# Top-k over 16 tokens with eight heads a pass, gathers behind the indices alone, and token rows turned ahead of the query product

### What does this kernel compute?

```python
PEER_HEADS = 8; PEER_N_KEYS = 128; PEER_TOPK = 16; PEER_D_KEY = 128      # D = 1024

def peer_ffn(xm, wq, keys, u_tab, v_tab):
    ...
    q = (xc @ wq).reshape(PEER_CHUNK, PEER_HEADS, PEER_D_KEY)
    s1 = jnp.einsum('chd,hkd->chk', q[..., :half], keys[:, 0])
    s2 = jnp.einsum('chd,hkd->chk', q[..., half:], keys[:, 1])
    v1, i1 = lax.top_k(s1, PEER_TOPK)
    v2, i2 = lax.top_k(s2, PEER_TOPK)
    cand = (v1[..., :, None] + v2[..., None, :]).reshape(PEER_CHUNK, PEER_HEADS, n_cand)
    cid = (i1[..., :, None] * PEER_N_KEYS + i2[..., None, :]).reshape(...)
    top, pos = lax.top_k(cand, PEER_TOPK)
    eid = jnp.take_along_axis(cid, pos, axis=-1).reshape(PEER_CHUNK, PEER_HEADS * PEER_TOPK)
    g = jax.nn.softmax(top, axis=-1)
    u = jnp.take(u_tab, eid, axis=0)
    a = jax.nn.gelu(jnp.einsum('cd,ced->ce', xc, u), approximate=False)
    coef = g * a
    return jnp.einsum('ce,ced->cd', coef, jnp.take(v_tab, eid, axis=0))
```

### What was edited?

A top-k pass now holds 16 tokens with all eight heads: partition `q * 32 + s * 16 + t` has token `t` of head `2 * q + s`. The key scores of two heads go to the same 32 rows, the two products adding up, with zeros in `qT` where the other head stands, so `qT` is zeroed at the start and has a place for each group of tokens. Layer 0 has three groups, from the tokens 0, 16 and 18, layer 1 two. Selection, one-hots and reduction work on one set, half as wide. `by_token` brings the result to one column for each token: it multiplies with a mask of two columns, transposes in blocks of 32, and adds the two halves. The first pass of a layer runs alone, as before; the others run in ten parts between dot products, and each has its own exponential on ScalarE. A semaphore `indexed` tells GpSimd that a group's indices are there, ahead of the gates (`picked`). The transposes of `xf` to token rows, and their split in two, stand ahead of the query product.

```diff
-TOPK_PARTS = 13
-SECOND_EXP = 8
+TOPK_PARTS = 10
+EXP_AFTER = 5
 FIRST = (0, NT)
 COUNT = (NT, TOK)
 
 
+GROUP_AT = ((0, GT, NT - GT), (0, GT))
+GROUP_0 = (0, len(GROUP_AT[0]))
+N_GROUPS = sum(len(at_) for at_ in GROUP_AT)
...
+def group_of(layer, t):
+
+    k = min(t // GT, len(GROUP_AT[layer]) - 1)
+    return GROUP_0[layer] + k, t - GROUP_AT[layer][k]
...
+        qT = sb("qT", [P, HEADS, len(GROUP_AT[0]), TOK])
...
+        ghalf = sb("ghalf", [P, HALVES])
+        expert = sb("expert", [P, TOPK])
+        wide = sb("wide", [P, 2, HALVES, TOPK])
+        gateT = sb("gateT", [P, N_GROUPS, GT])
+        index = sb("index", [P, N_GROUPS, GT], U32)
...
+            ch.inc(g.memset(qT[:], 0.0))
...
-                    batch, col = (0, t) if layer == 0 and t < TOK else (1, t - 2) if layer == 0 else (2, t)
-                    if col == 0 or (batch == 1 and t == TOK):
-
-                        e.wait_ge(S["picked"], batch + 1)
+                    group, col = group_of(layer, t)
+
+                    e.wait_ge(S["indexed"], group + 1)
...
-                linear(f"wq{layer}", 1, xf, n)
-                turn_rows((1, 6)[layer], y_rows, 4, strips_of(n))
                 for c in range(NC):
                     ins = nc.tensor.transpose(PS[0:n, 6 + c // 4, c % 4 * P:(c % 4 + 1) * P], xf[:, c, 0:n], ident)
                 ins.then_inc(S["rows_out"], 1)
-
-            def key_scores(batch, first):
-                for st in range(HSETS):
-                    for hq_ in range(HG):
-                        h = st * HG + hq_
-                        for half in range(2):
-                            lo = half * 64
-                            ins = mm(PS[hq_ * TOK:(hq_ + 1) * TOK, half, st * KEYS:(st + 1) * KEYS],
-                                     qT[lo:lo + 64, h, first:first + TOK], keys[lo:lo + 64, h, :], start=True, stop=True)
-                ins.then_inc(S["key_scores"], 1)
+                linear(f"wq{layer}", 1, xf, n)
+                turn_rows((1, 6)[layer], y_rows, 4, strips_of(n))
+
+            def key_scores(layer, k):
+
+                group = GROUP_0[layer] + k
+                for half in range(2):
+                    if half:
+
+                        e.wait_ge(S["half_scores"], group + 1)
+                    lo = half * 64
+                    for q in range(HEADS // 2):
+                        for s in range(2):
+                            h = 2 * q + s
+                            ins = mm(PS[q * TOK:(q + 1) * TOK, k % 2, half * KEYS:(half + 1) * KEYS], qT[lo:lo + 64, h, k, :],
+                                     keys[lo:lo + 64, h, :], start=s == 0, stop=s == 1)
+                    ins.then_inc(S["key_scores" if half else "half_scores"], 1)
...
-            key_scores(0, 0)
+            for k in range(2):
+                key_scores(0, k)
...
-            key_scores(1, 2)
+            key_scores(0, 2)
...
-            key_scores(2, 0)
+            for k in range(2):
+                key_scores(1, k)
...
+                e.wait_ge(S["rows_out"], layer + 1)
+                act(x_rows[0:n, :], PS[0:n, 6:8, :].rearrange("p b t -> p (b t)"), ACT.Copy).then_inc(S["x_high"], 1)
                 e.wait_ge(S["ring_used"], through(f"wq{layer}"))
                 copy_strips(1, n)
                 e.wait_ge(S["rows_turned"], (2, 7)[layer])
-                act(by_half(qT[:, :, 0:n], strips_of(n)), turned(4, n, strips_of(n)), ACT.Copy).then_inc(S["qT"], 1)
-                e.wait_ge(S["rows_out"], layer + 1)
-                act(x_rows[0:n, :], PS[0:n, 6:8, :].rearrange("p b t -> p (b t)"), ACT.Copy).then_inc(S["x_high"], 1)
+
+                strips = strips_of(n)
+                for s in range(2):
+                    heads = turned(4, n, strips)[:, :, s::2, :]
+                    to = qT[:].rearrange("p (h i) g t -> p h i g t", h=strips)[:, :, s::2, :, s * GT:(s + 1) * GT]
+                    if strips == 4:
+                        ins = act(to[:, :, 0, 0:HALVES, :], heads[:, :, 0, :].rearrange("p h (g t) -> p h g t", t=GT), ACT.Copy)
+                    else:
+                        for k, first in enumerate(GROUP_AT[layer]):
+                            ins = act(to[:, :, :, k, :], heads[:, :, :, first:first + GT], ACT.Copy)
+                ins.then_inc(S["qT"], 1)
...
-                if t == SECOND_EXP:
-                    gate_exp(1)
+                if t % GT == EXP_AFTER and t // GT < len(GROUP_AT[0]) - 1:
+                    gate_exp(t // GT + 1)
...
-            gate_exp(2)
+            gate_exp(GROUP_0[1])
             act(warm[:, 6:7], eps[:], ACT.Gelu)
             for t in range(TOK):
+                if t == EXP_AFTER:
+                    gate_exp(GROUP_0[1] + 1)
...
-            def topk_keys(half, st):
-                s = PS[:, half, st * KEYS:(st + 1) * KEYS]
-                lo, hi = sel_v[:, half, st, 0:8], sel_v[:, half, st, 8:16]
+            def topk_keys(k, half):
+                s = PS[:, k % 2, half * KEYS:(half + 1) * KEYS]
+                lo, hi = sel_v[:, half, 0:8], sel_v[:, half, 8:16]
                 ch(v_.max(lo, s))
-                ch.inc(v_.max_index(sel_i[:, half, st, 0:8], lo, s))
+                ch.inc(v_.max_index(sel_i[:, half, 0:8], lo, s))
                 ch(v_.match_replace(rep[:, 0:KEYS], lo, s, NEG))
                 ch(v_.max(hi, rep[:, 0:KEYS]))
-                ch(v_.max_index(sel_i[:, half, st, 8:16], hi, rep[:, 0:KEYS]))
-
-            def topk_pairs(st):
-                ch(tt(cand.rearrange("p (a b) -> p a b", a=TOPK), sel_v[:, 0, st, :].unsqueeze(2).broadcast_to([P, TOPK, TOPK]),
-                      sel_v[:, 1, st, :].unsqueeze(1).broadcast_to([P, TOPK, TOPK]), ALU.add))
-                ps = pos[:, st * TOPK:(st + 1) * TOPK]
-                ch(v_.max(top[:, st, 0:8], cand))
-                ch.inc(v_.max_index(ps[:, 0:8], top[:, st, 0:8], cand))
-                ch(v_.match_replace(rep, top[:, st, 0:8], cand, NEG))
-                ch(v_.max(top[:, st, 8:16], rep))
-                ch(v_.max_index(ps[:, 8:16], top[:, st, 8:16], rep))
-
-            n_picks = HSETS * TOPK
+                ch(v_.max_index(sel_i[:, half, 8:16], hi, rep[:, 0:KEYS]))
 
             def one_hot(half):
 
-                ch(tt(eq[half], dig[:, half, :].unsqueeze(2).broadcast_to([P, n_picks, TOPK]),
-                      iota[:].unsqueeze(1).broadcast_to([P, n_picks, TOPK]), ALU.is_equal))
-                e4 = eq[half].rearrange("p (s k) a -> p s k a", s=HSETS)
-                ch(tt(e4, e4, sel_f[:, half].unsqueeze(2).broadcast_to([P, HSETS, TOPK, TOPK]), ALU.mult))
-
-            def topk_part(batch, part):
-
-                if part < 4:
+                ch(tt(eq[half], dig[:, half, :].unsqueeze(2).broadcast_to([P, TOPK, TOPK]),
+                      iota[:].unsqueeze(1).broadcast_to([P, TOPK, TOPK]), ALU.is_equal))
+                ch(tt(eq[half], eq[half], sel_f[:, half].unsqueeze(1).broadcast_to([P, TOPK, TOPK]), ALU.mult))
+
+            def by_token(to, k, values, halves):
+
+                ch(tt(wide[:, k], values.unsqueeze(1).broadcast_to([P, HALVES, TOPK]),
+                      halves.unsqueeze(2).broadcast_to([P, HALVES, TOPK]), ALU.mult))
+                flat = wide[:, k].rearrange("p s t -> p (s t)")
+                ch(v_.transpose(wide[:, 1 - k].rearrange("p s t -> p (s t)"), flat))
+                return tt(to, wide[:, 1 - k, 0, :], wide[:, 1 - k, 1, :], ALU.add)
+
+            def topk_part(layer, k, part):
+
+                group = GROUP_0[layer] + k
+                if part < 2:
                     if part == 0:
-                        e.wait_ge(S["key_scores"], batch + 1)
-                    topk_keys(part // 2, part % 2)
-                    if part == 3:
+                        e.wait_ge(S["key_scores"], group + 1)
+                    topk_keys(k, part)
+                    if part == 1:
                         e.nop().then_inc(S["topk_read"], 1)
-                elif part < 6:
-                    topk_pairs(part - 4)
-                elif part == 6:
-                    tt(gate[:], top[:], top[:, :, 0:1].broadcast_to([P, HSETS, TOPK]), ALU.subtract).then_inc(S["gate_d"], 1)
+                elif part == 2:
+                    ch(tt(cand.rearrange("p (a b) -> p a b", a=TOPK), sel_v[:, 0, :].unsqueeze(2).broadcast_to([P, TOPK, TOPK]),
+                          sel_v[:, 1, :].unsqueeze(1).broadcast_to([P, TOPK, TOPK]), ALU.add))
+                    ch(v_.max(top[:, 0:8], cand))
+                    ch.inc(v_.max_index(pos[:, 0:8], top[:, 0:8], cand))
+                    ch(v_.match_replace(rep, top[:, 0:8], cand, NEG))
+                elif part == 3:
+                    ch(v_.max(top[:, 8:16], rep))
+                    tt(gate[:], top[:], top[:, 0:1].broadcast_to([P, TOPK]), ALU.subtract).then_inc(S["gate_d"], 1)
+                    ch(v_.max_index(pos[:, 8:16], top[:, 8:16], rep))
+                elif part == 4:
                     ch.inc(ts(dig[:, 0, :], pos[:], 4, None, ALU.logical_shift_right))
```

(90 more changed lines are left out.)

### Where does the old version spend its time?

How to read it: one execution, slowest core, us unless ns; L and a number is a source line. 1 busy time by engine, 2 the same in 40 slices (tenths; PEclk the granted TensorE clock), 3 DMA queues, 4 the chain that set the end, 5 groups by cost and what they waited for, 6 DMA issues and landing times.

```text
span 552.7 us, 4939 instructions; the slowest of 8 cores (532.5 to 552.7 us)
## 1 busy us (share of the span) xinstructions
PE 395.2 (72%) x1892; PEld 153.9 (28%) x1892; DVE 187.1 (34%) x460; ACT 86.5 (16%) x226; POOL 69.4 (13%) x92
## 2 busy tenths in 40 slices
PE   3758999999898672158768765599765057966874
PEld 2303586564453221012111111222422011211211
DVE  0334110311110267158634341300317624343433
ACT  3200100212231021012211111200102111111111
POOL 2000002000000001212323320000000223223310
PEclk9957966987697896555896776599978557588676
DMA  8999998424089999999999999999993199999992
GB/s 244 339 334 336 337 341 302 163 95 152 33 297 309 343 331 349 341 348 321 347 336 339 339 342 336 336 345 341 336 333 140 44 299 333 341 341 336 337 339 71
DMA packets 23864, 160.65 MB, mean 291 GB/s; under 512 B 3584, under 2 KB 3712, under 8 KB 4896
## 3 DMA queue, kind: packets, MB, share of 16 engines
q1 hardware_dynamic: 14336, 91.12, 48.8%
q0 software_dynamic: 9504, 69.21, 37.2%
HBM read 160.19 MB, written 0.13 MB: 290 GB/s over the span
## 4 chain that ended last, share of the span: by engine, by line
DMA 43%; PE 37%; DVE 11%; issue 4%; ACT 2%; SPq 1%; POOL 1%; POOLq 0%; ACTq 0%; DVEq 0%
DMA ring<-uv,index 29%; DMA ring<-mod_t 10%; PE PS L473 7%; PE PS L718 5%; PE PS L452 4%; DMA ring<-wq_t 3%; PE PS L519 3%; PE PS L567 3%; DVE ring L1172 2%; PE PS L581 1%; PE PS L603 1%; SPq L336 1%; POOL ring L426 1%; PE PS L631 1%; PE PS L630 1%
## 5 line engine op out<-in xcount | busy, mean ns | idle before, releaser
L718 PE MATMUL PS<-ring,coef 128*34 128x512 f32 (+1 forms) x264 | 101.1, 857 | 99.4 <-ACT coef L908 99.4
L1172 DVE CUSTOM_DVE_ANT_0 ring<-ring,PS 128x1024 f32<-128x1024 f32 x66 | 80.6, 1221 | 137.7 <-DMA ring<-uv,index 130.0
L426 POOL DMA_INDIRECT ring<-uv,index x66 | 62.4, 945 | 375.9 <-DVE gateT L1162 232.5
L452 PE MATMUL PS<-ring,scol 128*32 128x512 f32 (+1 forms) x448 | 56.1, 626 | 11.9 <-DMA ring<-mod_t 11.9
L709 PE MATMUL PS<-x_rows,pick_row 98*128 98x512 f32 x132 | 63.0, 570 | 0.0
L718 PEld LDWEIGHTS PS<-ring,coef 128*34 128x34 f32 (+1 forms) x264 | 11.3, 128 | 137.2 <-ACT coef L908 136.6
L709 PEld LDWEIGHTS PS<-x_rows,pick_row 98*128 98x128 f32 x132 | 26.6, 250 | 80.5 <-issue 76.0
L904 ACT ACTIVATE gelus<-dots 128x1 f32<-128x1 f32 x66 | 13.4, 203 | 206.5 <-DVE dots L1172 206.5
L452 PEld LDWEIGHTS PS<-ring,scol 128*32 128x32 f32 x448 | 12.7, 118 | 41.4 <-DMA ring<-mod_t 22.5
L473 PE MATMUL PS<-big,xf 128*34 128x512 f32 x96 | 21.0, 593 | 0.0
L908 ACT ACTIVATE coef<-gelus,gateT 128x1 f32<-128x1 f32 x66 | 19.4, 295 | 2.1
(11 more groups left out here) (216 smaller groups left out, 349.3 us busy)
## 6 DMA issues: line engine op xcount, KB each, us to landing
ring<-mod_t SPq DMA_DIRECT2D x48, 1024.0 KB, 17.4
big<-cin_t SPq DMA_DIRECT2D x12, 1024.0 KB, 21.5
ring<-wq_t SPq DMA_DIRECT2D x8, 1024.0 KB, 13.5
ring<-win_t SPq DMA_DIRECT2D x4, 1024.0 KB, 32.4
ring<-wout_t SPq DMA_DIRECT2D x4, 1024.0 KB, 6.0
ring<-cout_t SPq DMA_DIRECT2D x4, 1024.0 KB, 22.7
big<-xa_in SPq DMA_DIRECT2D x4, 584.0 KB, 9.1
big<-qb_w SPq DMA_DIRECT2D x1, 1152.0 KB, 30.7
```

The lines of the kernel that those rows point to most:

```text
L426: g.indirect_dma_start(ring[slot][:], None, uv[layer], bass.IndirectOffsetOnAxis(ap=index[:, batch, col:col + 1], axis=0))\
L452: ins = mm(PS[g * MODW:(g + 1) * MODW, 3, 0:n], scol[:, c, :], w[:, i, g, :], start=c == 0, stop=c == NC - 1)
L718: ins = mm(PS[64 * h:64 * h + count, 2, :], band[:, NT - 1 - t:NT - 1 - t + count], ring[TOKEN_AT[n][0]][:, D + h * HALF:D + (h + 1) * HAL ...
L1172: v_.tensor_tensor_reduce(out=first, in0=first, in1=PS[:, b:b + 2, :].rearrange("p b t -> p (b t)"), scale=1.0, scalar=0.0, op0=ALU.mult, ...
```

### How fast was the old version?

| | |
|---|---|
| time, median of 3 runs | 553.51 us (552.06 to 554.54) |
| span of the profiled execution, slowest core | 552.7 us |
| spans of the eight cores | 532.5 to 552.7 us |
| PE busy | 395.2 us (72%) |
| DVE busy | 187.1 us (34%) |
| ACT busy | 86.5 us (16%) |
| POOL busy | 69.4 us (13%) |
| read from memory | 160.19 MB, 290 GB/s over the span |
| the chain that ended last | DMA 43%, PE 37%, DVE 11% |
| token gathers (L426) | 66, median 12.1 us from issue to landing |

### What was predicted before the run?

Layer 0 is bound by DMA transfers; in layer 1 the weight stream has run dry, so an earlier first gather moves the end equally. 553.5 - 10.6 + 1 given back = 544 us, range 541 to 549.

### Did it help?

The edit saved 1.5% of the run time.

| | before | after |
|---|---|---|
| time, median of 4 runs each | 553.4 us | 544.73 us |
| lowest and highest | 552.06 to 554.54 us | 543.14 to 549.75 us |
| ratio, with its 95% interval | | 0.9847 [0.9803, 0.9891] |
| span of the profiled execution, slowest core | 552.7 us | 541.3 us |

The kernel is 8.7 us faster by the medians, and by the interval of the ratio 6 to 11 us; the forecast was 9.5 us. In some executions of every kernel the cores of one die are granted a lower clock and the time is some per cent longer; the ratios, and the times compared in the experiments, leave these out (here the one of 549.75 us). The slowest core is core 2 in the profile before and core 7 in the one after. The page after: its head, the DMA rate in 40 slices, the chain by engine and line, and three of the costliest groups.

What follows compares the result with a forecast made beforehand.

Steps and rivals of the forecast that it cites:

- Layer 0 counts nothing: Layer 0: DMA engines are full, so gathers 9 or 10 us earlier only swap places with weights; nothing counted.
- The shorter pass: Layer 1, first top-k: key selection saves 3.5 us, pair selection 2.8, one-hots to reduction 1.6, no gate wait less fold 0.6.
- The earlier start of the pass: Layer 1: first pass starts when key scores are done, transposes moving behind an earlier load wait; 2.1 us saved.
- What is given back: Layer 1: second pass between dots and extra ScalarE swap Gelu to Exp and back, mostly hidden by five gathers; 1 us lost.
- The danger named in the forecast: Pass parts and table swaps drain the five-slot ring, 4 us for each of three passes: 556 us; chance of slower 0.03.

### Why the forecast of 9.5 us met 8.7 us

**The main cause.** The 8.7 us (553.4 to 544.73 us, ratio 0.9847 [0.9803, 0.9891]) come from layer 1, where the weight stream has run out and no gather can start before the first top-k pass is done. The pass over 16 tokens with one set of heads takes 10.58 us from its first operation to the first gather, the pass over 32 tokens with two sets took 19.18 us; that is 8.6 us. With 8.7 us of needless VectorE work put ahead of the first indices in layer 1 alone, 6.4 us of the gain were gone (550.85 against 544.43 us), and by the stages of the trace 7.3 us. With the same work ahead of the first indices in layer 0 alone, the kernel kept all of it: ratio 0.9842 [0.9797, 0.9886].

**Layer 0 counts nothing.** Right. The forecast said that gathers and the next mixer's weights share DMA engines that are busy all the time there, so that an earlier gather only changes places with weights. The trace after shows 336 GB/s at a DMA share of 0.99 in the middle of that stretch, as before. Its first gather goes out 8.6 us earlier after the first top-k operation, and the tokens behind the layer are normed 161.3 us after that operation, beside 161.2 us before. With 8.7 us of needless work ahead of the first indices of layer 0 it took 160.8 us. The saving exists on VectorE and does not reach the end of the layer, where the transfers set the pace.

**The shorter pass.** Right in mechanism and size. The forecast took 3.5 us from key selection, 2.8 from pair selection, 1.6 from the one-hots and their sum, and 0.6 from not waiting for the gates, less the fold: 8.5 us. Measured: 8.6 us, on every core within 0.02 us. As forecast, the one-hots didn't halve: 0.69 us at 512 elements a partition became 0.43 at 256. The Trainium skill, "VectorE: DVE Perf Modes", section "The TRN2 errata — SBUF-src ops pay a fixed extra latency per instruction", gives (N + 151) / 0.96 ns for an fp32 add of two tensors. Taken as an estimate for these comparisons it makes 0.69 us and 0.42 us, with which the trace agrees.

**The earlier start of the pass.** This is the term that was mis-sized: 2.1 us forecast, 0.4 us measured. The forecast let the pass start at 416.5 us instead of 418.58 on the slowest core before. The key scores ended there at 417.29 (416.18 + 1.11), so 1.3 us of the 2.1 are the gap between them and the pass, and 0.8 us are the transposes. On that core the last loads of the query weights came late (its product took 9.45 us with its waits). The forecast took that wait for the rule and held that the eight transposes of the token rows would vanish in it. On five of the eight cores before, the product runs without such a wait, and after the change on six of eight: what TensorE waits for is the normed tokens. So the transposes moved from behind the product to ahead of it, on the same chain.

Core 5 before shows what stood behind the product, which ends at 408.42: transposes, ScalarE's copy of them, VectorE's split, and only then the pass.

```profile
409.26 1.04 PE L691 MATMUL PS<-pack,xf 128*32 128x128 f32 x8
...
410.23 0.67 PE L700 MATMUL PS<-keys,qT 64*32 64x128 f32 x32
410.33 1.01 ACT L896 ACTIVATE x_rows<-PS 32x1024 fp32r<-32x1024 f32 x1 [0.49 <-PE PS L691]
...
411.38 1.22 DVE L1101 TENSOR_TENSOR x_rows<-PS,x_rows 32x1024 fp32r<-32x1024 f32 x1 [2.45 <-ACT x_rows L896]
412.62 0.30 DVE L1107 MAX8 sel_v<-PS 128x8 f32<-128x128 f32 x1
```

After the change the first top-k operation follows the key scores at once (core 7: 418.45 + 1.50, then 419.99), so the gap did vanish. But 48 products of the key scores in 1.50 us stand ahead of it, where 32 in 0.67 us had stood; the forecast had not priced that. From the end of the product to the first top-k operation 4.19 us became 3.07, a saving of 1.1 us. The transposes take 1.1 to 1.9 us ahead of the product, and some of that is got back because the product behind them takes 4.3 to 5.2 us where no load holds it up, and not 5.3 to 5.7. From normed tokens to the first top-k operation the median is 9.57 us after and 9.85 before; with the transposes put back it is 9.80 us, beside 9.37 us of the changed kernel run with it. By the means of the eight cores, in which late loads count, it is 10.0 us after and 10.6 before, and 9.9 us with the transposes put back beside 9.6.

**What is given back.** The forecast took 1 us for the second pass and the extra swap of ScalarE's tables in layer 1. From the first gather of layer 1 to the end there are 113.5 us after and 112.7 us before, which looks like 0.8 us. But with that pass and its swap left out (half of the tokens then use the experts of others) the kernel took 544.27 us, ratio 0.9831 [0.9777, 0.9886] beside 0.9847, and that stretch 112.9 us. The cost is between nothing and 1 us; the runs don't resolve it. The danger named in the forecast, that the five slots would run dry at each interleaved pass and bring 556 us, didn't come: on core 7 the DMA share is 0.99 or 1.00 in every window from 212 to 310 us and from 436 to 490 us, in which these passes lie.

**The sum.** 8.6 us for the pass and 0.4 for the start, less at most 0.8 given back, are 8.2 to 9.0 us, and 8.7 were measured. The forecast had 8.5 + 2.1 - 1 = 9.6. Times alone can't tell 9.6 from 8.7, as their interval reaches from 6.0 to 10.9 us; by the stages the start was taken 1.7 us too high, and a cost that was perhaps taken high too covers some of that. That the total came so close is in part luck.

### What carries over to other kernels?

A latency that is shortened pays only where the transfers behind it have nothing else to move: look at the DMA rate in that very stretch, since the same 8.6 us were worth nearly all in one layer and nothing in the other. Read a wait on all cores before building on it; the slowest core's wait for a load was the exception here. When work is moved ahead of a product, ask what the product waits for in most cases: behind a load wait it is free, behind the product's own input it isn't.

### What did the runs show of the hardware?

- TensorE's granted clock goes with the faster product behind the transposes. Windows around the product of layer 1: core 5 before (the product starts at 402.70 us), core 5 after (transposes from 400.31, product from 402.13 to 406.52), core 7 after (transposes from 410.65, product from 411.71 to 416.92). The third value from the end is the granted clock, 0.50 being the level of 1.2 GHz and 1.00 that of 2.4 GHz.

```profile
400.50:402.70 2.20, 0.63 (x2) 0.50 (x2) 1.52 (x6) 0.00 (x0) 0.00 (x0) 0.50 0.96 320
402.70:407.00 4.30, 4.29 (x44) 2.01 (x48) 0.00 (x0) 0.00 (x0) 0.00 (x0) 0.51 0.98 341
407.00:408.50 1.50, 1.43 (x28) 0.56 (x20) 0.00 (x0) 0.00 (x0) 0.00 (x0) 1.00 0.95 328
```

```profile
400.30:402.20 1.90, 1.89 (x12) 1.10 (x16) 0.00 (x0) 0.00 (x0) 0.00 (x0) 0.50 1.01 362
402.20:406.60 4.40, 4.32 (x64) 2.04 (x64) 1.22 (x2) 1.02 (x2) 0.00 (x0) 0.83 0.97 335
```

```profile
410.60:411.70 1.10, 1.05 (x8) 0.70 (x8) 0.00 (x0) 0.00 (x0) 0.00 (x0) 0.91 0.96 320
411.70:414.70 3.00, 3.00 (x30) 1.39 (x33) 1.22 (x1) 1.01 (x1) 0.00 (x0) 0.50 0.99 328
414.70:417.00 2.30, 2.22 (x40) 1.03 (x32) 0.00 (x1) 0.00 (x1) 0.00 (x0) 0.96 0.65 256
```

  TensorE had done little while the tokens were normed (0.63 us of work in 2.20 on core 5 before), at the lower level, and a stretch at that level follows or soon begins. It may cover the first 4.3 us of the product, or the transposes and the start of the product, or begin behind the transposes. On the two cores after, transposes and product take 6.2 and 6.3 us together: a slow block of 1.9 us with a product of 4.4 us on core 5, a fast block of 1.1 us with a product of 5.2 us on core 7. The product alone took 5.3 to 5.7 us before, so putting the small block first cost 0.5 to 1 us of chain and not the 1.1 to 1.9 us that it takes.
- A swap of ScalarE's tables held the engine for the 1.28 us of the load, with the next operation 0.02 us behind it and the one before 0.02 us ahead. The Trainium skill, "ScalarE: Activation LUTs", section "What ACT_TABLE_LOAD costs", gives 1283 ns for the load, with which the trace agrees, and another 1380 ns of drain for each switch. No such gap stands beside the load at 452.60 us, so here the measurement differs.
